# A new plan of buffers for the weight stream: three more buffers out of the descriptor scratch, twelve slots loaded early

## The chip, the cores and the metric

The kernel runs on the 8 cores of one Trainium2 chip. Each core has its own engines (TensorE or PE, VectorE or DVE, ScalarE or ACT, GpSimd or POOL, SyncE or SP), its own SBUF and 16 DMA engines. All 8 run the same program; they do not talk to each other. The metric is the device time in microseconds (us) of the slowest core, as the median of several executions. Before the change it is 680.99 us (three runs, 679.1 to 681.92).

## The reference, cut to what matters

One sequence of 256 tokens, 1,024 channels, float32, goes through two blocks.

```python
# first block: attention/retention mixer, then a convolved feed-forward
x = x + rms_norm(mix, norm_mix_post)
h = rms_norm(x, norm_ffn_pre)
u = causal_conv3(h @ w_up)              # 1024 -> 2 x 2816
x = x + rms_norm((gelu(gate) * val) @ w_down, norm_ffn_post)
# second block: HGRN2 (a gated linear attention) beside Hyena (a long filter by FFT)
q, zf, zb, inp, og, hy, gates = split(rmsnorm(x) @ w_in)
y_a = rmsnorm(hgrn2(silu(q), zf, zb, inp)) * silu(og) @ w_branch_a
x0, x1, v = split(short_conv(hy)); y_b = (x0 * fftconv(v * x1, filters)) @ w_branch_b
x = x + (sigmoid(g_a) * y_a + sigmoid(g_b) * y_b) @ w_out
# PEER: 8 heads, top 16 of 16,384 experts by product keys
s = (rmsnorm(x) @ w_q) . subkeys -> 16 experts per token and head
x = x + sum_k gelu(u[e_k] . x) * g_k * v[e_k];  out = rmsnorm(x)
```

## The kernel before

Every core computes the first block for all 256 tokens. In the second block it computes what all tokens need (the Hyena channels x1 and v, and the two decay projections) in full, and the rest for its own 32 tokens only.

**The weight stream.** All large weights lie in one DRAM tensor `stream` of slots of 128 x 2,048 floats; each slot is two *halves* of 128 x 1,024 floats, 512 KB. There are 17 slots up to the feed-forward (`W_FFN` = 17), 33 slots of the feed-forward, and from `W_SECOND` = 50 on the second block's: 8 `hyena`, 8 `decay` (these 16 are *full*: used for all tokens) and 44 *own* slots (`x0`, `query`, `gate_b`, `output_gate`, `gate_a`, `branch_b`, `value`, `branch_a`, `out` of 4 slots each, `peer` of 8), used for the core's 32 tokens. Halves of full slots and of the first block are split in two float32r parts: ACT rounds a half (`ring_hi`, L1744), POOL subtracts to get the rest (`ring_lo`, L1285), and PE multiplies with both. Halves of own slots are used as they are.

**Places.** A half lives in a place: places 0 to 5 are the ring, which all split halves go through in turn; 6 to 9 (`late_ring`) and 10 to 15 (`high_ring`) lie over `x`, `h_both` and `ring_hi`, free only after the last decay slot; from `ZONE` = 16 on they are 1,024-float units of the large tensor `big` (place 16 + n is unit n), which also holds all other intermediate data. `PLACES_OF` says where each own slot goes, `places()` fills the table, `free_from(h)` says after how many multiplied halves its place is free, and `DATA_GONE` adds waits where other data lay there.

**The queue.** SP issues every half in one fixed order, `ISSUED`, made by `issue_order()`: the first block's halves in order, with some *early* own halves put between them from half `2 * W_FFN + 7` = 41 on (one behind every fourth half), then each full slot followed by the own slots that `OWN_BEHIND` names. Before each half SP waits until `free_from(h)` halves have been multiplied and for what `data_gone(h)` names, so whatever SP waits for holds up all halves behind it:

```python
for h in ISSUED:
    if free_from(h):
        sp.wait_ge(S["half_multiplied"], free_from(h))        # L1271's release
    for name, value in data_gone(h):
        sp.wait_ge(S[name], value)                            # L1270
    sp.dma_start(raw_place(h), dram["stream"][h // 2, :, half(h)])...
```

Before the change 15 halves are early: `x0` 0 to 3 and `query` 0 to 2 whole, and the first half of `query` 3.

**PE's order** (`pe_second`) is: `hyena` n (two halves), each followed by the own slots of `BESIDE_HYENA[n]`; then `decay` 0 to 7 with an `output_gate` or `gate_a` slot behind each and Hyena's Fourier products between them; the last is `decay` 7, then `gate_a` 3. Then come the small chains for 32 tokens: `branch_b`, the attention levels, `value`, `branch_a`, `out`, `peer` 0 to 3, the first similarities, `peer` 4 to 7, the last similarities. One own slot is 16 rows of PE in the trace, 1.07 us.

**PEER.** DVE picks 16 of the 32 experts of each row from the first similarities (`experts(0)`; the first eight are written at L1133) and 16 from the last (`experts(1)`). POOL gathers the rows of `peer_u` and `peer_v`, 64 indirect DMAs of 512 KB each (L539). Before the first it waits for the last half of the stream and for the first eight experts; the first 16 gathers have tiles of their own, and the 17th needs the first tile back, which DVE frees with its first product (L1199), behind `experts(1)`.

```python
pool.wait_ge(arrived[arrives_at(last)[0]], 16 * loads(last))
for n, (table, k) in enumerate(GATHERS):
    pool.wait_ge(S["experts_ready"], k // 8 + 1)
    if last_user(n) is not None:
        pool.wait_ge(*used(*GATHERS[last_user(n)]))
    pool.indirect_dma_start(...)                              # L539
```

**The filter spectrum.** Hyena's filter is transformed in two parts: `filter_spectrum(0)` ahead of the feed-forward, `filter_spectrum(1)` behind it (PE, 16 products of 128 x 512); ACT copies them to `KR` and `KI` (L1772). `DF1` holds the matrix for it and `DFT` the one for the data.

## Time and profile before

| | |
|---|---|
| median of 3 runs | 680.99 us |
| profiled execution, its own time | 684.47 us |
| its span on the slowest core (core 3) | 682.7 us, 1.8 us less than its time |
| spans of all cores | 670.3 to 682.7 us |
| busy: PE, PE weight load | 558.4 (82%), 431.7 (63%) |
| busy: DVE, ACT, POOL | 354.2 (52%), 303.1 (44%), 395.0 (58%) |
| moved by DMA | 164.39 MB, mean 241 GB/s |

How to read it: times are us from the start of the span of core 3. By the timeline the first block's mixer runs to about 171, the feed-forward from 171 to 357, the eight hyena slots to about 437, the decays to 497, the small chains to about 566, and the gathers and their sums to the end. A "busy" PE is one with work in its pipe. The DMA share is the mean busy share of the 16 DMA engines; GB/s is what they moved.

### The profile page before, as it was taken

Reading aid. Unit: us, or ns where it says so; the run is one execution under the profiler, and the core shown is the slowest. Engines: PE = TensorE matmul, PEld = TensorE weight load, DVE = VectorE, ACT = ScalarE, POOL = GpSimd, SP = SyncE. Lnnn points to the kernel's source line nnn. Section 1 sums busy time; section 2 is a strip of 40 time slices with the busy share of each in tenths; the row PEclk is TensorE's granted clock in tenths of the full one; section 3 lists DMA queues with packets and bytes.
Section 4 is the critical chain, followed back from the end, with each engine's and each line's share of the span. In section 5 each row is a group of like instructions: output and inputs, shape, how many; then the busy total and the mean of one; then the engine's idle time right before and its main releaser. Section 6 shows DMA issues by size and latency. Waiting matters only on the chain.

```text
span 682.7 us, 10297 instructions; the slowest of 8 cores (670.3 to 682.7 us)
## 1 busy us (share of the span) xinstructions
PE 558.4 (82%) x4084; PEld 431.7 (63%) x4084; DVE 354.2 (52%) x739; ACT 303.1 (44%) x501; POOL 395.0 (58%) x224
## 2 busy tenths in 40 slices
PE   4899899999999999999999999999968661042325
PEld 3678698975988888888885677869835320010011
DVE  1363655824455556666656235579970154764340
ACT  3671575755646565555577455647323102020010
POOL 2979563165779798888782586647300007365730
PEclk9999999999999999999999999999979995555555
DMA  8779723174698989988967979949999969999993
GB/s 221 221 239 275 246 75 111 65 216 124 155 302 230 223 254 223 240 235 230 238 194 204 342 229 318 291 132 288 317 336 309 330 241 276 285 294 338 326 323 135
DMA packets 44356, 164.39 MB, mean 241 GB/s; under 512 B 5188, under 2 KB 5588, under 8 KB 43284
## 3 DMA queue, kind: packets, MB, share of 16 engines
q1 hardware_dynamic: 32532, 116.75, 58.4%
q0 software_dynamic: 11344, 44.36, 20.3%
q10 hardware_dynamic: 432, 2.62, 1.3%
q8 instruction: 33, 0.54, 0.3%
q14 instruction: 15, 0.12, 0.1%
HBM read 162.53 MB, written 1.18 MB: 240 GB/s over the span
## 4 chain that ended last, share of the span: by engine, by line
PE 65%; DMA 15%; DVE 9%; ACT 4%; issue 3%; another core or an unknown queue 1%; POOL 1%; POOLq 0%; SPq 0%; DVEq 0%; ACTq 0%
PE ps L1220 63%; DMA ring<-in_stream 5%; DMA big<-in_peer_v,big 3%; DMA late_ring<-in_stream 3%; DVE big L1199 3%; DMA high_ring<-in_peer_v,big 2%; DMA identity<-in_ident 1%; PE ps L1520 1%; ACT ring_hi L1744 1%; DVE ps L2266 1%; POOL ring_lo L1285 1%; ACT h_both L1757 1%; POOL big L539 1%; PE ps L1365 0%
## 5 line engine op out<-in xcount | busy, mean ns | idle before, releaser
L1285 POOL TENSOR_TENSOR ring_lo<-ring,ring_hi 128x1024 fp32r<-128x1024 f32 x128 | 307.0, 2423 | 139.1 <-ACT ring_hi L1744 138.7
L1220 PE MATMUL ps<-h_both,ring_hi 128*128 128x512 f32 (+1 forms) x800 | 219.6, 346 | 2.1 <-DVE h_both L2018 1.8
L1220 PE MATMUL ps<-big 128*32 128x256 f32 (+12 forms) x1356 | 138.4, 404 | 90.3 <-issue 43.1
L1744 ACT CAST ring_hi<-ring 128x1024 fp32r<-128x1024 f32 x128 | 132.4, 1051 | 89.9 <-DMA ring<-in_stream 89.6
L1220 PE MATMUL ps<-h_both,ring_lo 128*128 128x256 f32 x608 | 170.9, 281 | 0.0
L1220 PEld LDWEIGHTS ps<-big 128*32 128x32 f32 (+5 forms) x1356 | 71.2, 142 | 145.7 <-issue 79.2
L1220 PEld LDWEIGHTS ps<-h_both,ring_hi 128*128 128x128 f32 x800 | 137.9, 190 | 29.0 <-issue 9.4
L1220 PEld LDWEIGHTS ps<-h_both,ring_lo 128*128 128x128 f32 x608 | 115.3, 190 | 0.3
L1220 PE MATMUL ps<-ring_hi,h_both 128*128 128x512 f32 (+1 forms) x320 | 83.1, 344 | 0.9 <-POOL ring_lo L1285 0.9
L1220 PEld LDWEIGHTS ps<-ring_hi,h_both 128*128 128x128 f32 x320 | 56.4, 192 | 10.1 <-issue 2.5
L539 POOL DMA_INDIRECT big<-in_peer_u,big x32 | 30.2, 945 | 53.4 <-DMA late_ring<-in_stream 35.3
L1199 DVE CUSTOM_DVE_ANT_0 big<-big,ps 128x1024 f32<-128x1024 f32 x32 | 37.4, 1218 | 34.4 <-DMA big<-in_peer_u,big 28.5
L1220 PE MATMUL ps<-ring_lo,h_both 128*128 128x512 f32 (+1 forms) x160 | 54.5, 341 | 0.0
L2261 DVE SCALAR_TENSOR_TENSOR big<-ps,vecs,big 128x255 f32<-128x255 f32 (+1 forms) x88 | 36.3, 475 | 29.0 <-ACT big L1957 29.0
L942 ACT ACTIVATE big<-big,stat 128x8 f32<-128x8 f32 x4 | 1.2, 300 | 91.7 <-DVE big L1199 91.7
L2266 DVE TENSOR_TENSOR ps<-big 128x256 f32<-128x256 f32 x22 | 36.9, 1679 | 6.8 <-ACT big L1939 5.1
L539 POOL DMA_INDIRECT big<-in_peer_v,big x28 | 26.2, 936 | 20.0 <-PE ps L1220 10.8
L1220 PE MATMUL ps<-ring_hi,ffn_hi 128*128 128x512 f32 x88 | 34.6, 393 | 0.1
L1220 PE MATMUL ps<-ring_hi,ffn_lo 128*128 128x512 f32 x88 | 34.4, 391 | 0.0
L1220 PE MATMUL ps<-ring_lo,ffn_hi 128*128 128x512 f32 x88 | 34.3, 390 | 0.0
L1220 PEld LDWEIGHTS ps<-ring_lo,h_both 128*128 128x128 f32 x160 | 30.7, 192 | 3.1
L2252 DVE TENSOR_TENSOR ps<-ps,big 128x512 f32<-128x512 f32 x18 | 12.5, 697 | 38.0 <-ACT big L1953 37.9
(298 smaller groups left out, 618.5 us busy)
## 6 DMA issues: line engine op xcount, KB each, us to landing
ring<-in_stream SPq DMA_DIRECT2D x142, 512.0 KB, 6.0
big<-in_stream SPq DMA_DIRECT2D x64, 512.0 KB, 8.2
late_ring<-in_stream SPq DMA_DIRECT2D x8, 512.0 KB, 14.7
...
```

The lines of the kernel that those rows point to most:

```text
L539: pool.indirect_dma_start(TILES[TILE_OF[n]], None, dram["peer_" + table], bass.IndirectOffsetOnAxis(EXPERT_ROW[:, k:k + 1], 0)).then_inc(g ...
L942: A.activation(ACTS[:, 8 * b:8 * b + 8], DOTS[:, 8 * b:8 * b + 8], ACT.Gelu_apprx_tanh, scale=rstd).then_inc(S["picks_act"], 1)
L1199: V.tensor_tensor_reduce(out=u_rows, in0=u_rows, in1=ps[:, 6:8, :].rearrange("p a b -> p (a b)"), scale=1.0, scalar=0.0, op0=ALU.mult, op1 ...
L1220: return nc.tensor.matmul(out, lhsT, rhs, start=start, stop=stop, skip_group_check=True)
L1285: P.tensor_tensor(rest_place(h), raw_place(h), rounded_place(h).bitcast(fp32), ALU.subtract).then_inc(S["split_lo"], 1)
L1520: last = nc.tensor.transpose(ps[:, n // 4 if qt else u % 2, (n % 4) * 128:(n % 4 + 1) * 128], SM[:, u % 2, r, jt * 128:(jt + 1) * 128], id ...
L1744: A.copy(rounded_place(h), raw_place(h)).then_inc(S["split_hi"], 1)
L1757: A.activation(dst, src, ACT.Copy, scale=scale).then_inc(S["operand_hi"], 1)
L2252: V.tensor_tensor(sums, sums, CONV[:, i % 2], ALU.add).then_inc(S["columns_summed"], 1)
L2261: V.scalar_tensor_tensor(y, ffn_place(i, j)[:, 0:SEQ - s], vecs[:, bass.ds(col, 1)], y, ALU.mult, ALU.add).then_inc(S["ffn_tap"] if tap el ...
L2266: V.tensor_tensor(gated, CONV[:, i % 2, 0, :], CONV[:, i % 2, 1, :], ALU.mult).then_inc(S["ffn_product"], 1)
```

## The change

It gives the stream other places and another order, and moves other data out of their way.

- `big` grows from 32,768 to 35,840 floats a partition (units 32, 33 and 34), and the program is built with `dynamic_dma_scratch_size=4096` bytes a partition, the room for the descriptors of POOL's DMAs; `big` grows by 12,288 bytes.
- 24 halves are early, all of `x0`, `query` and `gate_b`, one behind every second half of the feed-forward from half 41 on. All 24 count on one semaphore (`x_second_loaded`), and PE waits for all of them before it uses the first.
- `PLACES_OF`, `OWN_BEHIND`, `DATA_GONE` and `TOGETHER` are new. The wait for `x_stored` leaves SP's queue; `ACT` and `DVE` wait for it instead before they write `X0T` and `X0_TAPS`.
- `BESIDE_HYENA` puts two slots behind `hyena` 0 and one behind the last.
- `KI`, the odd filter spectrum, moves to 4096, where the feed-forward's operands were; `DF1`, `DFT`, `own_h` and `window` move into `aux`. POOL therefore loads `DFT` later: behind the rests of `hyena` 0 and after `kernel_spectrum` 4, which `filter_spectrum(1)` signals.

Lines of the diff without their context:

```diff
...
-BESIDE_HYENA = [OWN_FIRST[a:b] for a, b in ((0, 1), (1, 3), (3, 4), (4, 6), (6, 7), (7, 9), (9, 10), (10, 12))]
+BESIDE_HYENA = [OWN_FIRST[a:b] for a, b in ((0, 2), (2, 4), (4, 5), (5, 7), (7, 9), (9, 10), (10, 11), (11, 12))]
...
-PLACES_OF = {("x0", 0): zone(7, 8), ("x0", 1): zone(20, 21), ("x0", 2): zone(14, 15), ("x0", 3): zone(11, 31),
...
-DATA_GONE = ((("query", 3), 1, "xn_transposed", 12), (("gate_b", 2), 0, "x_stored", 16), (("gate_b", 2), 0, "xn_ready", 6),
-             (("gate_b", 1), 0, "kernel_spectrum", 4), (("branch_b", 0), 0, "spectrum_product", 2),
-             (("branch_b", 3), 0, "y_spectrum", 1), (("out", 3), 0, "keys_ready", 8))
-OWN_BEHIND = {("hyena", 2): [("gate_b", 0), ("gate_b", 2), ("gate_b", 1), ("query", 3)], ("hyena", 4): [("gate_b", 3)],
-              ("hyena", 6): slots("output_gate", 2), ("hyena", 7): [("output_gate", 2)], ("decay", 0): [("output_gate", 3)],
-              ("decay", 1): [("gate_a", 0)], ("decay", 2): [("gate_a", 1)], ("decay", 3): [("gate_a", 2)],
-              ("decay", 5): [("gate_a", 3), ("branch_b", 0)], ("decay", 6): [("branch_b", 1)],
-              ("decay", 7): slots("branch_b", 4)[2:] + [slot for name in ("value", "branch_a", "out") for slot in slots(name, 4)]
-              + slots("peer", 8)}
+PLACES_OF = {("x0", 0): zone(7, 8), ("x0", 1): zone(9, 10), ("x0", 2): zone(14, 15), ("x0", 3): zone(11, 31),
+             ("query", 0): zone(16, 17), ("query", 1): zone(26, 27), ("query", 2): zone(28, 29), ("query", 3): zone(30, 34),
+             ("gate_b", 0): zone(20, 21), ("gate_b", 1): zone(0, 1), ("gate_b", 2): zone(32, 33), ("gate_b", 3): zone(18, 19),
+             ("output_gate", 0): zone(10, 11), ("output_gate", 1): zone(2, 3), ("output_gate", 2): zone(14, 15),
+             ("output_gate", 3): zone(26, 27), ("gate_a", 0): zone(16, 17), ("gate_a", 1): zone(28, 29),
+             ("gate_a", 2): zone(23, 30), ("gate_a", 3): zone(32, 33), ("branch_b", 0): zone(18, 19),
+             ("branch_b", 1): zone(2, 3), ("branch_b", 2): zone(14, 15), ("branch_b", 3): zone(6, 7),
+             ("value", 0): zone(24, 25), ("value", 1): zone(16, 17), ("value", 2): zone(28, 29), ("value", 3): zone(23, 30),
+             ("branch_a", 0): zone(32, 33), ("branch_a", 1): (0, 1), ("branch_a", 2): (2, 3), ("branch_a", 3): (4, 5),
+             ("out", 0): (6, 7), ("out", 1): (10, 11), ("out", 2): (12, 13), ("out", 3): (14, 15),
+             ("peer", 0): zone(0, 1), ("peer", 1): zone(2, 3), ("peer", 2): zone(6, 7), ("peer", 3): zone(24, 25),
+             ("peer", 4): zone(16, 17), ("peer", 5): (0, 1), ("peer", 6): (2, 3), ("peer", 7): (4, 5)}
+EARLY = [slot for slot in slots("x0", 4) + slots("query", 4) + slots("gate_b", 4)]
+DATA_GONE = ((("gate_b", 1), 0, "kernel_spectrum", 2), (("output_gate", 1), 0, "kernel_spectrum", 4), (("gate_a", 2), 0, "xn_transposed", 12),
+             (("branch_b", 3), 0, "spectrum_product", 2), (("value", 0), 0, "y_spectrum", 1), (("peer", 0), 0, "keys_ready", 8))
+OWN_BEHIND = {("hyena", 2): [("output_gate", 1)], ("hyena", 4): [("output_gate", 2), ("output_gate", 0)],
+              ("hyena", 5): [("gate_a", 0)], ("hyena", 6): [("output_gate", 3), ("gate_a", 1)], ("hyena", 7): [("gate_a", 2)],
+              ("decay", 1): [("gate_a", 3)], ("decay", 2): [("branch_b", 0)], ("decay", 4): [("branch_b", 1)],
+              ("decay", 5): [("branch_b", 2), ("branch_b", 3)],
+              ("decay", 7): [slot for name in ("value", "branch_a", "out") for slot in slots(name, 4)] + slots("peer", 8)}
...
-    if PLACE[h] in zone(7, 8, 20, 21, 28, 29, 14, 15, 11, 31, 16, 17, 26, 27, 18):
+    if PLACE[h] in [place for slot in EARLY for place in PLACES_OF[slot]]:
-    early = own_halves("x0", 4) + own_halves("query", 4)[:7]
+    early = [h for slot in EARLY for h in slot_halves(slot)]
-        n, odd = divmod(h - (2 * W_FFN + 7), 4)
+        n, odd = divmod(h - (2 * W_FFN + 7), 2)
...
-TOGETHER = ([[p] for p in range(RING)] + [[p, p + 1] for p in range(RING, ZONE, 2)]
-            + [zone(*units) for units in ((16, 17), (18, 23), (2, 3), (4, 5), (28, 29), (14, 15), (12, 13, 6, 7), (26, 27, 24, 25))])
-NARRIVED = len(TOGETHER) + 1
+TOGETHER = ([[p] for p in range(RING)] + [[6, 7], [10, 11], [12, 13], [14, 15]]
+            + [zone(*units) for units in ((16, 17), (2, 3), (28, 29), (14, 15), (6, 7), (26, 27, 24, 25), (23, 30), (32, 33),
+                                          (18, 19), (10, 11, 0, 1))])
+NARRIVED = len(TOGETHER)
...
-    if h in own_halves("x0", 4):
-        return len(TOGETHER), 8
+    if (SECOND[h // 2 - W_SECOND] if h >= 2 * W_SECOND else None) in EARLY:
+        return len(TOGETHER), 2 * len(EARLY)
...
-    return (before // together + 1) * together
+    return (before // together + 1) * together + (n == len(TOGETHER))
...
-        arrived = [ctx.enter_context(nc.semaphore(f"slot_arrived_{n}")) for n in range(NARRIVED)]
+        arrived = [ctx.enter_context(nc.semaphore(f"slot_arrived_{n}")) for n in range(NARRIVED)] + [S["x_second_loaded"]]
...
-        big = sb("big", [128, 32768])
+        big = sb("big", [128, 35840])
...
-        KR, KI = area(24576, 2, D), area(0, 2, D)
+        KR, KI = area(24576, 2, D), area(4096, 2, D)
...
-        DF1 = area(9776, 4, 256)
+        DF1 = aux[:, 1280:2304].rearrange("p (a b) -> p a b", a=4)
...
-        X0T, X0_TAPS = area(20480, 512), area(21504, 3, KC, OWN)
+        X0T, X0_TAPS = area(13056, 512), area(12288, 3, KC, OWN)
-        DFT = area(30720, 4, 128)
+        DFT = aux[:, 1280:1792].rearrange("p (a b) -> p a b", a=4)
-        LF = Z(1, KC, SEQ)
+        LF = Z(0, KC, SEQ)
-        X_AGAIN = Z(0, TOK, D)
-        GBT, OGT, QTOK, GAT = (area(19456 + 256 * n, 2, 128) for n in range(4))
-        FO_AT, E_AT = 31232, 31744
+        X_AGAIN = Z(2, TOK, D)
+        GBT, OGT, QTOK, GAT = (area(34816 + 256 * n, 2, 128) for n in range(4))
+        FO_AT, E_AT = 22528, 31744
-        X0O = area(23056, KC, OWN)
+        X0O = area(23040, KC, OWN)
...
-        X2, XG2, JUNK = area(30720, 2, 128), area(31744, 2, 128), area(30976, 256)
+        X2, XG2, JUNK = area(23296, 2, 128), area(31744, 2, 128), area(32000, 256)
...
-        SK, QTOK2 = Z(11, 2048), area(15360, 2, 2, 128)
+        SK, QTOK2 = late_ring[:, 2:4, :].rearrange("p a b -> p (a b)"), area(15360, 2, 2, 128)
...
-        own_h, window = area(2048 * 11, KC, OWN), area(2048 * 11 + 256, KC, WINDOW)
+        own_h = aux[:, 1792:2048].rearrange("p (c t) -> p c t", c=KC)
+        window = aux[:, 2048:2320].rearrange("p (c t) -> p c t", c=KC)
...
+            rests(2 * W_FFN + 6, 2 * SLOT["hyena", 1])
+            pool.wait_ge(S["kernel_spectrum"], 4)
-            rests(2 * W_FFN + 6, 2 * SLOT["hyena", 4])
+            rests(2 * SLOT["hyena", 1], 2 * SLOT["hyena", 4])
...
+            act.wait_ge(S["x_stored"], 16)
...
+            dve.wait_ge(S["kernel_spectrum"], 4)
...
+                    dve.wait_ge(S["x_stored"], 16)
...
-    nc = bacc.Bacc("TRN2", target_bir_lowering=False, num_devices=CORES)
+    nc = bacc.Bacc("TRN2", target_bir_lowering=False, num_devices=CORES, dynamic_dma_scratch_size=4096)
```

## Rows read from the trace of the kernel before

**Rows 1.** Chain of waits that ended last, in order of time: start, length, what.
```profile
367.69 70.06 PE ps L1220 x496
...
542.53 19.30 DMA late_ring<-in_stream
```
**Rows 2.** Windows, feed-forward, chains, gathers: busy us (x instructions) per engine, clock, DMA share, GB/s.
```profile
225.00:250.00 25.00, 25.00 (x131) 21.21 (x130) 15.77 (x29) 16.58 (x25) 21.71 (x9) 1.00 0.90 233
...
500.00:557.00 57.00, 42.95 (x684) 24.94 (x688) 15.96 (x60) 10.01 (x26) 1.61 (x3) 0.91 0.99 320
563.00:672.00 109.00, 29.96 (x241) 10.30 (x244) 51.80 (x130) 9.18 (x14) 59.30 (x64) 0.52 0.96 306
```
**Rows 3.** Tile `ring`, window 190 to 357: its instructions and its DMAs' landing.
```profile
L1285 POOL TENSOR_TENSOR ring_lo<-ring,ring_hi x60: 2389/2408/2613, 189.4 to 356.1; 128x1024 fp32r<-128x1024 f32 x60
L1744 ACT CAST ring_hi<-ring x60: 1031/1052/1057, 193.8 to 354.5; 128x1024 fp32r<-128x1024 f32 x60
...
DMA to landing us min/median/max: 4.6/5.7/9.3
```
**Rows 4.** Timeline of SP, 250 to 282: two early halves in a row.
```profile
268.68 0.84 SPq L1271 DMA_DIRECT2D big<-in_stream  x1
...
279.97 0.43 SPq L1271 DMA_DIRECT2D big<-in_stream  x1
```
**Rows 5.** Windows: one stretch of the hyena slots.
```profile
406.00:434.00 28.00, 28.00 (x236) 22.10 (x236) 16.59 (x30) 16.75 (x24) 16.69 (x7) 1.00 0.99 322
```
**Rows 6.** Waits of SP, 340 to 560: who for whom, total, times, longest.
```profile
SPq L1270 <- DMA residual<-big: 11.7, 1, 11.7
```
**Rows 7.** Timeline of PE, 345 to 372: the filter spectrum behind the feed-forward.
```profile
357.52 7.03 PE L1220 MATMUL ps<-big 128*128 128x512 f32 x16
```
**Rows 8.** Timeline of SP, 456 to 497: first and last two of eleven rows.
```profile
456.62 4.88 SPq L1271 DMA_DIRECT2D big<-in_stream  x4
...
487.81 0.80 SPq L1271 DMA_DIRECT2D big<-in_stream  x2
496.38 0.80 SPq L1271 DMA_DIRECT2D late_ring<-in_stream  x2
```
**Rows 9.** Windows of the last decays and of the end of the stream.
```profile
456.60:488.60 32.00, 32.00 (x278) 26.73 (x274) 31.39 (x29) 18.89 (x28) 18.36 (x9) 1.00 0.93 282
488.60:496.40 7.80, 7.80 (x84) 6.74 (x85) 7.52 (x21) 1.66 (x5) 0.00 (x0) 1.00 0.99 312
496.40:562.10 65.70, 46.10 (x732) 26.07 (x734) 22.76 (x88) 12.65 (x32) 1.61 (x4) 0.92 0.93 307
```
**Rows 10.** Timeline of PE, 545 to 563: the `peer` slots, idle before in brackets.
```profile
550.38 0.64 PE L1220 MATMUL ps<-ring,big 128*32 128x256 f32 x8 [1.27 <-DMA ring<-in_stream]
...
561.88 1.07 PE L1220 MATMUL ps<-late_ring,big 128*32 128x256 f32 x16 [1.41 <-DMA late_ring<-in_stream]
```
**Rows 11.** Timeline of POOL: the first and the 17th gather.
```profile
562.09 0.99 POOL L539 DMA_INDIRECT big<-in_peer_u,big  x1 [35.26 <-DMA late_ring<-in_stream]
...
590.73 0.94 POOL L539 DMA_INDIRECT big<-in_peer_u,big  x1 [9.49 <-DVE big L1199]
```
**Rows 12.** Timeline of DVE: the experts, and the first gathered row's product.
```profile
556.96 0.17 DVE L1133 CAST big<-big 128x8 uint32<-128x8 f32 x1
...
565.75 0.30 DVE L1147 MAX8 big<-ps 128x8 f32<-128x128 f32 x1 [1.43 <-PE ps L1220]
...
588.73 1.21 DVE L1199 CUSTOM_DVE_ANT_0 big<-big,ps 128x1024 f32<-128x1024 f32 x1
```
**Rows 13.** Timeline of DVE, 464 to 490: two equal products of Hyena's spectrum.
```profile
466.12 5.28 DVE L1043 TENSOR_TENSOR ps<-big 128x2048 f32<-128x2048 f32 x1
...
476.21 2.37 DVE L1043 TENSOR_TENSOR ps<-big 128x2048 f32<-128x2048 f32 x1
```
**Rows 14.** Timeline of POOL, 464 to 490: two subtractions of the split.
```profile
464.47 4.76 POOL L1285 TENSOR_TENSOR ring_lo<-ring,ring_hi 128x1024 fp32r<-128x1024 f32 x2
```
**Rows 15.** The page's DMA queues: packets, MB, share.
```profile
q0 software_dynamic: 11344, 44.36, 20.3%
```

11 lines of the change are left out of this document (removed).

## The prediction, written before the changed kernel was run

> **What bounds the kernel now.** I read the chain of waits in order of time first. From 367.7 to 437.7 it is PE alone [rows 1]; then comes a mixture of PE, DVE and ACT, and from 542.5 on a DMA: `late_ring<-in_stream`, 19.3 us. The windows say the same. In the feed-forward PE is busy 25 of 25 us while the DMA engines move 233 GB/s; from 500 to 557 PE is at 43 of 57 us and the DMA engines are full, share 0.99 at 320 GB/s; in the gathers they are full again, 0.96 at 306 [rows 2]. So bytes are cheap before 440 and dear after 500, and what counts is the hand-over: the end of the stream and the first gather. POOL issues the first gather at 562.09, after an idle of 35.26 us that ends with the last `late_ring` half [rows 11], while the eight experts it needs were written at 556.96 [rows 12]. From there on bytes bind: 64 gathers of 0.524 MB are 33.6 MB, at 306 GB/s 110 us, which is the 563 to 672 of the window.
>
> **More early halves.** 24 instead of 15, so 9 halves, 4.72 MB, move from behind the feed-forward into it. Its pace is PE's: from one early half to the next SP takes 279.97 - 268.68 = 11.29 us, four halves of 2.82 us each [rows 4]. Before, 5 halves in 11.3 us are 232 GB/s; after, 3 in 5.64 us are 279 GB/s, for the 48 halves from 41 to 88. Can the DMA engines carry it? In a stretch of the hyena slots, with all engines at work and PE never idle, they carried 322 GB/s [rows 5]. Can the ring? A half is asked for when the one six places before it has been multiplied and is needed five halves later, 14.1 us. Of these its landing takes 5.7 (at most 9.3), the rounding 1.05 and the subtraction 2.41 [rows 3]: 9.2 in the median, 12.8 in the worst case. A second early half puts at most one more transfer, 0.524 / 0.320 = 1.6 us, ahead of a half. 12.8 + 1.6 is just over 14.1, so single stalls of under 1 us are possible; I count 0, and the other end is among the rivals.
>
> **SP's wait for `x_stored`** goes. It held SP 11.7 us [rows 6], but the ring halves behind it came in time: PE ran on without a gap [rows 1]. Removing it gives 0; it could only give something if `hyena` 3 had come late. The new waits for the same store on ACT and DVE stand ahead of `X0T` and `X0_TAPS`, which come long after it; 0.
>
> **Moved data.** `KI` is written by the same ACT copies after the same products, over operands that no one reads any more: 0. `own_h`, `window` and `DF1` are the same instructions at other addresses: 0. PE's wait for all 24 early halves at once is met: half 88 is asked for (88 - 34) x 2.82 = 152 us after the start of the feed-forward, 171, so at 323, and PE uses the first after 367.7. `BESIDE_HYENA` only reorders slots, where PE is the bound and their sum stays: 0. `DFT` is now loaded behind `kernel_spectrum` 4, at 357.52 + 7.03 = 364.55 [rows 7]. Queued behind it on POOL are the subtractions of `hyena` 1, for which PE waits; it needs them after two products and two slots, at 367.7 + 2 x 2.8 + 2 x 1.07 = 375.4 at the earliest, and they can be there at 364.6 + 0.6 + 2.4 = 367.6: 7.8 us are left, 0. But one subtraction now lies at 365 to 368, beside DVE's norm, which is on the path. Of two equal DVE products one took 5.28 us, the other 2.37 [rows 13], and the long one began within POOL's two subtractions of 464.47 [rows 14]. 
>
> **The end of the stream, where the gain is.** Behind the last decay slot SP sends 32 halves in either plan: before from `branch_a` 0 on, at 496.38 [rows 8]; after also from `branch_a` 0 on, since its place is `gate_a` 3's, multiplied at about 496.9. The early halves take nothing from these 32. What they take is the backlog ahead of them. From 496.4 to 562.1 the DMA engines moved 65.7 x 307 = 20.17 MB [rows 9]. Asked for in that time were 32 halves (16.78 MB) and POOL's three tables (0.13, 0.26 and 1.05, so 1.44 MB), 18.22 MB. The other 1.95 MB were still under way at 496.4, although SP had asked for nothing since 488.6 [rows 8]. From 456.6 to 488.6 SP asks for 22 halves; in the new order it is 16: `branch_b` 2 and 3, `decay` 6 and 7, `value` 0 to 3. That is 3.15 MB less, where 282 to 312 GB/s are moved either way [rows 9]. Last come `value` 2, POOL's reload of the residual (1 MB) and `value` 3, 3.15 MB from about 480 on: 10.1 us at 312, and `value` 3, asked for at 487.8 as now, lands about 6 us later. So the DMA engines are empty by about 494, begin again some 2 us after `branch_a` 0 is asked for at 496.9 (of the shortest landing, 4.6 us [rows 3], 1.6 are the bytes; of the other 3.0 I count two thirds ahead of them), and need 18.22 MB / 307 = 59.3 us: done at 558.2, 3.9 us earlier than now. I take 307 as it is the rate of this very stretch. At the 320 of rows 2 it is 555.8; at the 282 of rows 9 it is 563.5, 1.4 later than now.
>
> **What is late next.** PE waited 1.27 us for `peer` 3's second half and 1.41 for `peer` 7 [rows 10]. With all landings 3.9 earlier the first wait goes, and the first eight experts come some 1.5 earlier, at 555.5; so the stream still decides the first gather, at 558.2 + 0.2, 3.7 us earlier. DVE is through with the first experts at 565.75 - 1.43 = 564.3 now [rows 12], 562.8 then, and starts on the last ones 2.9 earlier. They run to 588.73, 23.0 us beside POOL's first 16 issues, and only then may the 17th gather go; POOL had been idle 9.49 us [rows 11, 12]. The bytes of the first 16, 8.4 MB, last 27 us, about as long, so the shift of what follows lies between DVE's 2.9 and the bytes' 3.7. I take 3.3. `peer` 7's halves now arrive singly (places 4 and 5) and PE can start one before the last lands: 0.5 us at most, hidden by DVE.
>
> **The sum:** 0 up to 496, -3.3 behind it. The profiled execution took 684.47 us, its span 682.7; it becomes 681.2. The median of the runs is 3.5 below the profiled one, 680.99, and becomes 677.7.
>
> **The rivals.**
> *No gain.* The 32 halves run at a lower rate once the backlog is gone: at 18.22 / 63.2 us = 288 GB/s the stream ends at 562.1 as now. For it: 282 over the 32 us just before [rows 9]. Against it: 320 in rows 2. 681.
> *More gain.* At 320 the stream ends at 555.8, and the experts, at 555.5, are the next bound: 6.3 us for the first gather, less for DVE. 675.
> *Slower, by the feed-forward.* If 233 GB/s at a share of 0.90 [rows 2] are a real load, the engines are full at 259 GB/s, and 3 halves take 6.07 us, not 5.64: 0.43 x 24 = 10.4 us. The ring's lead takes some of it, 14.1 - 9.2 = 4.9 us in the median, 1.3 in the worst case, which leaves 5.5 to 9.1; with the tail's gain 683.2 to 686.8, and I write 685. It decides from the point where 279 GB/s are more than the engines give in the feed-forward. Against it stand rows 5.
> *Slower, by POOL's descriptors.* `big` takes 12,288 bytes of the scratch and 4,096 are left. POOL's queue moved 11,344 packets [rows 15], 709 on each of 16 engines, 8 a gather. If less room made POOL wait for older gathers, its 1.21 us a gather would grow; at 2.0 the 48 later ones would take 96 us instead of the 82 that their bytes take: 14 more, 692. 
> *Slower, by collisions of POOL and DVE*, the 2.9 us above with the tail's gain lost behind it: 684.
>
> **How the numbers follow.** The forecast 0.48 (its own range 675.5 to 679.5), no gain 0.18, more gain 0.12, feed-forward 0.14, descriptors 0.05, collisions 0.03. A measurement of this kernel can tell about 0.5%, 3.4 us, from no change. Faster, below 677.6: 0.26 of the forecast and all of "more gain", 0.38. Within: 0.22 of the forecast and 0.18, 0.40. Slower, above 684.4: mostly the last three, 0.22. The range that leaves out at most 2 in 10 is 672.5 to 684.5.
>
> **What would show it.** In the feed-forward, between 200 and 320, the rate rises from 233 to about 280 GB/s with PE still at 25 of 25; a wait of PE for `ring_lo` there speaks for the first slower rival. SP no longer waits for the store. Between 493 and 498 the DMA share falls well below 1. POOL's first gather comes at about 558 on this core, still behind a stream half, and the 17th at about 587. The gathers keep their 1.21 us an issue. I am wrong if the first gather stays at 562 with a DMA share of 1 before 496, for then the backlog was not what I removed, and if the feed-forward ends later than 357.

## The result, and the profile after

The changed kernel is slower by 0.9%. Over 14 executions its median is 689.52 us (683.68 to 699.76), that of the kernel before 682.25 over 14; the ratio is 1.0088, with a 95% interval of 1.0053 to 1.0123. In some executions of every kernel the cores of one die run at a lower clock and the time is longer, and all ratios here leave these out. Forecast were 677.7 us and a range of 672.5 to 684.5, so both the sign and the range were missed.

The profiled execution took 688.93 us, its slowest core 686.4. First the spans of all cores of the changed kernel:

```profile
core: us from the first to the last instruction, mean granted TensorE clock
core 0: 677.3 us, clock 0.901
core 1: 678.4 us, clock 0.897
core 2: 686.4 us, clock 0.905
core 3: 681.5 us, clock 0.903
core 4: 677.5 us, clock 0.907
core 5: 682.6 us, clock 0.906
core 6: 674.2 us, clock 0.906
core 7: 679.6 us, clock 0.910
```

Core 3, on which the prediction was worked out, is 1.2 us *faster* than before (682.7), and that for a reason that the plan did not bring ("The 17th gather" below). The time is made by another core. So the comparison has to be made on all eight. I cut each core's span at marks of PE and POOL that both kernels have: the first product of the feed-forward, its last, the first of `hyena` 0, the transposes behind `output_gate` 0, the first small product of the attention chains, and the first and last gather. Stages in us:

| stage | before | after | which cores of after |
|---|---|---|---|
| feed-forward, mean (longest core) | 187.7 (189.6) | 187.9 (191.8) | core 2 is the longest, core 4 has 190.6 |
| to `hyena` 0 (filter spectrum, norm) | 10.3 | 12.5 | 12.8 to 13.0 on seven, 10.1 on core 6 |
| `hyena` 0 to the transposes | 70.1 | 71.9 | 70.8 to 73.6 |
| transposes to the attention chains | 64.1 | 64.1 | equal on all |
| from there to the first gather (the tail) | 60.6 | 58.6 | 57.5 to 60.3 |
| first to last gather | 92.0 | 91.8 | |
| mean span | 677.4 | 679.7 | |

Two stages grew, by 2.2 and 1.8 us; the tail shrank by 2.0 where 3.3 were forecast; and two cores, 2 and 4, lost time in the feed-forward. One by one:

**The norm ahead of `hyena` 0.** Timelines of core 3 of the changed kernel, one row of DVE, two of POOL, four of PE (start, length, what; idle before in brackets):

```profile
364.28 3.19 DVE L2018 TENSOR_SCALAR big<-big,stat 128x1024 f32<-128x1024 f32 x1 [0.27 <-ACT stat L1773]
...
364.00 0.55 POOL L515 DMA_DIRECT2D aux<-in_dft  x1 [6.13 <-PE ps L1227]
364.57 2.34 POOL L1292 TENSOR_TENSOR ring_lo<-ring,ring_hi 128x1024 fp32r<-128x1024 f32 x1
...
367.53 1.75 PE L1372 MATMUL ps<-identity,big 128*128 128x128 f32 x8 [2.89 <-DVE big L2018]
369.54 0.77 PE L1227 MATMUL ps<-h_both,ring_hi 128*128 128x512 f32 x1 [0.26 <-DVE h_both L2025]
...
370.32 0.63 PE L1227 MATMUL ps<-h_both,ring_hi 128*128 128x512 f32 x1
...
371.43 0.40 PE L1227 MATMUL ps<-h_both,ring_hi 128*128 128x512 f32 x1
```

The same scaling took 0.76 us before:

```profile
364.90 0.76 DVE L2011 TENSOR_SCALAR big<-big,stat 128x1024 f32<-128x1024 f32 x1 [0.27 <-ACT stat L1766]
```

POOL had been held by the new wait for `kernel_spectrum` and began just when DVE scaled the second half of the tokens. PE waited 2.89 us for the scaling, where before it waited 0.29 on this core and 0.45 to 0.47 on six others. Then it ran the first products at 0.63 us, where they took 0.44 before and take 0.40 once the clock is back: the clock had gone from 1.00 to its lower level, as the windows of the same core say (busy time and count of each engine, clock, DMA share, GB/s):

```profile
363.00:367.50 4.50, 1.64 (x10) 0.86 (x8) 4.00 (x4) 0.83 (x3) 2.89 (x2) 1.00 0.79 257
367.50:369.50 2.00, 1.75 (x8) 1.35 (x8) 0.59 (x2) 1.46 (x5) 0.00 (x0) 0.57 0.93 186
369.50:371.30 1.80, 1.76 (x5) 1.57 (x6) 1.80 (x6) 1.80 (x6) 0.00 (x0) 0.53 0.86 344
371.30:375.00 3.70, 3.70 (x23) 3.21 (x22) 2.58 (x11) 3.49 (x5) 0.30 (x1) 1.00 0.20 63
```

The scaling takes 2.8 to 3.3 us on seven cores; on core 6 it stays at 0.75, and that is the core with the short stage. On cores 1 and 4 the lower clock lasts longest and reaches far into `hyena` 0; a window of core 1:

```profile
365.30:372.00 6.70, 5.94 (x19) 5.10 (x20) 4.97 (x16) 6.50 (x12) 0.79 (x1) 0.50 0.55 136
```

So part of what the next stage lost belongs here too.

**The hyena slots.** Core 3 of the changed kernel, DVE, POOL and PE ahead of `output_gate` 0:

```profile
432.13 2.61 DVE L1008 TENSOR_TENSOR big<-big,vecs 128x256 f32<-128x256 f32 x1
434.66 2.62 DVE L1009 TENSOR_TENSOR big<-big 128x256 f32<-128x256 f32 x1
...
426.89 10.11 POOL L1292 TENSOR_TENSOR ring_lo<-ring,ring_hi 128x1024 fp32r<-128x1024 f32 x4 [1.64 <-ACT ring_hi L1751]
...
441.15 1.07 PE L1227 MATMUL ps<-big,aux 128*32 128x256 f32 x16 [1.87 <-DVE big L987]
```

Before, the first of the three small operations on `x0`'s columns (L1001 then) took 0.41 us and lay between POOL's subtractions; now two of them meet a row of four, and DVE comes 4.4 us later to the work behind them, the sums of `hyena` 7 for which PE waits. Five cores, 3 to 7, wait 0.8 to 1.9 us there, and on each of them two of the three operations take 2.5 us or more; on cores 0 and 1 one does and on core 2 none, and they do not wait. Core 0 of the kernel before has two long ones as well, and is the only one there with a wait (0.57 us). The waits are 0.7 us on the mean core, so less than half of the 1.8 that the stage grew. The rest is on the cores whose clock was still low from the norm: core 1 has no wait and needs 72.5 us.

**The feed-forward.** Windows of 190 to 215 us, first core 2 of the changed kernel, then core 3 of the kernel before; both cores began the feed-forward late, at 172.4 and 171.0:

```profile
190.00:200.00 10.00, 10.00 (x69) 9.28 (x68) 6.51 (x8) 4.19 (x7) 6.38 (x3) 1.00 0.98 274
200.00:215.00 15.00, 11.51 (x56) 9.64 (x55) 7.69 (x14) 7.33 (x12) 10.75 (x6) 0.89 0.89 302
```

```profile
190.00:200.00 10.00, 9.85 (x61) 8.63 (x61) 3.44 (x5) 4.92 (x8) 6.29 (x3) 1.00 0.98 334
200.00:215.00 15.00, 14.68 (x78) 12.15 (x77) 10.57 (x19) 9.10 (x15) 15.00 (x7) 1.00 0.88 226
```

PE loses 3.5 of 15 us there, in one wait, and the clock falls. The timelines of ACT, DVE and PE of core 2 show where the wait comes from: ACT waits 5.0 us for a ring half and so comes late to the feed-forward's own work (206.74), DVE waits for that, and PE for DVE's `ffn_lo`.

```profile
205.79 1.05 ACT L1751 CAST ring_hi<-ring 128x1024 fp32r<-128x1024 f32 x1 [5.04 <-DMA ring<-in_stream]
...
207.19 2.36 DVE L2273 TENSOR_TENSOR ps<-big 128x256 f32<-128x256 f32 x1 [4.29 <-ACT big L1946]
...
210.51 0.50 PE L1227 MATMUL ps<-h_both,ring_hi 128*128 128x512 f32 x1 [3.50 <-DVE ffn_lo L2281]
```

The landing of the ring halves by the view of the tile, same core; the slowest of them is this one, asked for at 193.06:

```profile
DMA to landing us min/median/max: 4.2/5.8/12.7
```

Core 3 had 9.3 for the slowest before [rows 3]. Between 190 and 340 us the slowest landing of a core was 6.8 to 10.4 us before, 8.4 on the mean of the eight, and is 8.5 to 13.0 now, mean 10.2; the medians are 5.1 to 6.0 and 5.8 to 6.2. The rate rose about as forecast: between 200 and 320 us core 3 moved 273 GB/s at a DMA share of 0.95, before 237 at 0.90.

**The end of the stream.** Windows of core 3 of the changed kernel, and below them SP's last issues there:

```profile
460.00:480.00 20.00, 20.00 (x167) 15.94 (x167) 19.75 (x14) 13.64 (x19) 13.52 (x6) 1.00 0.78 242
480.00:496.00 16.00, 16.00 (x164) 13.47 (x163) 15.49 (x28) 7.48 (x13) 6.98 (x4) 1.00 0.89 291
496.00:506.00 10.00, 5.82 (x57) 5.04 (x55) 6.56 (x19) 2.44 (x5) 0.00 (x0) 0.92 0.67 201
506.00:556.00 50.00, 39.86 (x608) 23.57 (x612) 10.84 (x37) 9.33 (x24) 1.61 (x3) 0.81 0.99 332
556.00:564.70 8.70, 8.06 (x120) 4.97 (x116) 4.49 (x24) 0.95 (x3) 0.00 (x0) 1.00 0.22 87
```

```profile
501.45 0.80 SPq L1278 DMA_DIRECT2D big<-in_stream  x2
502.30 3.48 SPq L1278 DMA_DIRECT2D ring<-in_stream  x6
```

This half of the forecast came about. The backlog is gone: 0.89 and 0.67 of the DMA engines' time instead of 0.93 to 0.99 [rows 9]. Both kernels have 32 halves left at the same point, here at 501.45, which is 4.8 us ahead of the attention chains; it was 5.4 before. The stream is practically through by 556. Against the start of the attention chains its last half lands 4.6 us earlier on this core and 2.6 on the mean of the eight (57.8 us for 60.4). But the first gather of this core gains little, because it is no longer the stream that releases it:

```profile
564.74 0.99 POOL L543 DMA_INDIRECT big<-in_peer_u,big  x1 [28.78 <-DVE big L1140]
```

Against [rows 11] the releaser has changed from a DMA to DVE's first experts; so it has on core 5, while on the other six the stream's last half still releases it. The experts were written at 563.77, that is 57.5 us after the start of the attention chains (506.26); before it was 556.96 [rows 12] after 501.79, 55.2. On this core the arithmetic had become slower by 2.3 us, although PE waits for no half in it any more; on the mean of the eight the experts come as late as before (56.2 us behind the start of the chains, 56.1 before). Its largest piece is 160 products in a row; on PE's timeline and in windows, the changed kernel first:

```profile
523.26 14.90 PE L1227 MATMUL ps<-big 128*128 128x256 f32 x160 [0.66 <-ACT big L902]
...
523.20:530.00 6.80, 6.74 (x32) 4.92 (x32) 0.00 (x0) 1.43 (x3) 0.00 (x0) 0.63 0.98 300
530.00:538.00 8.00, 8.00 (x129) 5.46 (x128) 0.00 (x0) 2.37 (x5) 1.61 (x3) 1.00 1.01 345
```

```profile
516.50:529.00 12.50, 12.41 (x160) 8.71 (x160) 0.00 (x0) 3.79 (x8) 1.61 (x3) 1.00 1.00 319
```

The same 160 products take 12.4 us at a clock of 1.00 and 14.9 where it begins at the lower of its two levels.

**The 17th gather.** The prediction took DVE's 23.0 us from the experts of 565.75 to the first product [rows 12] as their price, for which POOL had been idle 9.49 us ahead of the 17th gather [rows 11]. About half of that is idle time: a timeline of DVE, core 3 of the kernel before, has waits of up to 3.1 us between steps of the last experts, without a releaser on this core. The same chain takes 11.3 us on core 5. Below it POOL's 17th gather on core 3 of the changed kernel:

```profile
578.36 0.30 DVE L1163 MAX8 big<-ps 128x8 f32<-128x128 f32 x1 [2.57 <-remote]
```

```profile
584.37 0.94 POOL L543 DMA_INDIRECT big<-in_peer_u,big  x1 [0.27 <-DVE big L1206]
```

It did not have to wait here, and came 19.6 us behind the first instead of 28.6. That is not the new plan's doing, as far as the profiles show: in each of the 14, whatever the kernel, the 17th gather waits 5 to 20 us on two to four cores of one die, and from the first gather to the end these cores need 119.5 us on the mean, the others 116.7. Before it was cores 1 to 3, after it is 5 and 7. In 13 of 14 profiles the slowest core is one of them; the exception is the changed kernel, whose slowest is core 2, with the long feed-forward. What DVE waits for there is open.

### The profile page after: what moved, and what is told of

Its sections match the earlier page's. It is cut to its first block, busy times and chain, and to the rows that moved or that the text cites. A ratio compares the mean times of both kernels' runs of the same rounds, so it can differ in the third digit from the quotient of the medians.

```text
span 686.4 us, 10300 instructions; the slowest of 8 cores (674.2 to 686.4 us)
## 1 busy us (share of the span) xinstructions
PE 558.7 (81%) x4084; PEld 434.0 (63%) x4084; DVE 362.6 (53%) x739; ACT 303.2 (44%) x501; POOL 396.9 (58%) x224
## 3 DMA queue, kind: packets, MB, share of 16 engines
q0 software_dynamic: 11344, 44.36, 19.6%
## 4 chain that ended last, share of the span: by engine, by line
PE 56%; DMA 22%; DVE 10%; ACT 5%; issue 4%; POOL 2%; SPq 0%; DVEq 0%; POOLq 0%; ACTq 0%
PE ps L1227 53%; DMA big<-in_peer_u,big 6%; DMA ring<-in_stream 6%; DMA big<-in_stream 4%; DMA high_ring<-in_peer_v,big 3%; DMA big<-in_cmp_values 2%; ACT ring_hi L1751 1%; POOL big L543 1%; DMA identity<-in_ident 1%; DVE ps L2273 1%; PE ps L1527 1%; DVE big L1206 1%; DVE ps L2241 1%; ACT h_both L1764 1%; PE ps L1480 1%
## 5 line engine op out<-in xcount | busy, mean ns | idle before, releaser
L1227 PE MATMUL ps<-h_both,ring_hi 128*128 128x512 f32 (+1 forms) x800 | 222.1, 349 | 5.6 <-DVE ffn_lo L2281 4.1
L1227 PE MATMUL ps<-big 128*32 128x256 f32 (+13 forms) x1052 | 93.6, 393 | 86.8 <-DMA big<-in_peer_v,big 77.1
L1227 PEld LDWEIGHTS ps<-big 128*32 128x32 f32 (+6 forms) x1052 | 54.3, 149 | 122.5 <-issue 51.4
L1227 PEld LDWEIGHTS ps<-ring_hi,h_both 128*128 128x128 f32 x320 | 55.5, 189 | 10.5 <-issue 3.0
L2273 DVE TENSOR_TENSOR ps<-big 128x256 f32<-128x256 f32 x22 | 44.3, 2015 | 16.8 <-ACT big L1946 15.4
L1227 PE MATMUL ps<-big,aux 128*32 128x256 f32 (+2 forms) x368 | 47.2, 430 | 0.0
## 6 DMA issues: line engine op xcount, KB each, us to landing
big<-in_cmp_values POOLq DMA_DIRECT2D x2, 1024.0 KB, 12.4
```

The source lines that it names most:

```text
L1227: return nc.tensor.matmul(out, lhsT, rhs, start=start, stop=stop, skip_group_check=True)
L2273: V.tensor_tensor(gated, CONV[:, i % 2, 0, :], CONV[:, i % 2, 1, :], ALU.mult).then_inc(S["ffn_product"], 1)
```

## The experiments

Theory A: the loss is two new collisions of DVE and POOL, at the norm and in the hyena slots. Theory B: it is the density of early halves in the feed-forward. They don't exclude each other. Each ratio is to the kernel before, executed on the same chip beside it.

**1. `dft_later`.** The load of `DFT`, with its wait, goes behind the rests of `hyena` 2.

```diff
-            rests(2 * W_FFN + 6, 2 * SLOT["hyena", 1])
+            rests(2 * W_FFN + 6, 2 * SLOT["hyena", 3])
             pool.wait_ge(S["kernel_spectrum"], 4)
             pool.dma_start(DFT..., dram["dft"]...)
-            rests(2 * SLOT["hyena", 1], 2 * SLOT["hyena", 4])
+            rests(2 * SLOT["hyena", 3], 2 * SLOT["hyena", 4])
```

> The changed kernel, with POOL's load of the DFT table moved from behind hyena 0's rests to behind hyena 2's (so that it no longer stands between two rests beside the norm). Theory A (the loss is two new waits of PE, at the norm and ahead of output_gate 0): the second scaling of the norm is back at 0.76 us from 3.2, the stage between the last FFN product and hyena 0 falls from 12.8 to 10.4 us on nearly all cores, the rest of the stages stays, and the time falls by some 2.5 us, to a ratio of about 1.005 with the kernel before. Theory B (the loss is denser DMA traffic in the feed-forward, which hits the slowest core): the norm is shorter all the same but the slowest core hardly moves, ratio 1.008.

Measured: 686.38 us, ratio 1.0058 (1.0036 to 1.0081). The stage is 10.3 us on the mean and at most 10.5. The row of the timeline of DVE, core 3:

```profile
361.35 0.75 DVE L2018 TENSOR_SCALAR big<-big,stat 128x1024 f32<-128x1024 f32 x1 [0.27 <-ACT stat L1773]
```

So the collision at the norm is shown, cause and size, and the hyena stage went with it, from 71.9 to 71.0 us, as the clock is at 1.00 again on all cores where it begins. Averaged over the executions, the mean core falls from 678.9 to 676.7; the ratio falls from 1.0088 to 1.0058, with intervals that overlap. And the profile shows B as well: four cores now have a feed-forward over 189.6 us, up to 191.9, three of them over 191.

**2. `two_behind`.** `BESIDE_HYENA` ends with two own slots behind `hyena` 7.

```diff
-... (0, 2), (2, 4), (4, 5), (5, 7), (7, 9), (9, 10), (10, 11), (11, 12) ...
+... (0, 2), (2, 4), (4, 5), (5, 7), (7, 8), (8, 9), (9, 10), (10, 12) ...
```

> The changed kernel, with own slots shared over the hyena slots so that two stand behind hyena 7 as before (and one behind hyena 4). Theory A: the idle time of PE of 0.8 to 1.9 us ahead of output_gate 0 goes, the stretch from hyena 0 to the transposes falls from 71.8 to about 70.5 us, and the time by 1 to 1.5 us, ratio 1.006. Theory B: no change of the time beyond 0.3%.

Measured: 690.11 us, ratio 1.0125 (1.0085 to 1.0165). The wait ahead of the slots behind `hyena` 7 stays, 0.4 to 2.6 us on six cores, and the stage is 72.4 us, not 70.5. My reason for the wait, too little cover behind the last hyena slot, fell. The timeline of core 3 of this kernel showed the reason that replaced it, DVE beside a row of POOL subtractions:

```profile
425.93 2.60 DVE L1008 TENSOR_TENSOR big<-big,vecs 128x256 f32<-128x256 f32 x1
428.46 2.62 DVE L1009 TENSOR_TENSOR big<-big 128x256 f32<-128x256 f32 x1
...
420.69 10.11 POOL L1292 TENSOR_TENSOR ring_lo<-ring,ring_hi 128x1024 fp32r<-128x1024 f32 x4 [1.80 <-ACT ring_hi L1751]
```

**3. `both`.** The two edits together.

> The changed kernel with both edits: DFT load behind hyena 2's rests, and two own slots behind hyena 7. Theory A: norm 10.4, hyena stage 70.5, so 3.5 to 4 us less than the changed kernel, ratio 1.002 to 1.004 with the kernel before; the tail from the last gate_a step to the first gather stays 2 us shorter than before, so the profile's mean span is about 676 (before 677.4). Theory B: ratio still 1.006 or more.

Measured: 687.95 us, ratio 1.0077 (1.0040 to 1.0115). The norm is 10.4, the hyena stage 71.1, the mean span 676.3, 1.1 below that of before as Theory A had it; but the slowest core is at 686.7, and three cores need 190.6 to 194.3 us for the feed-forward. The slowest is the one with 194.3, and its 17th gather waited 11.2 us as well, so this profile does not put all of it down to Theory B.

**4. `dense_early`.** The kernel *before*, with its own 15 early halves twice as dense; no other difference.

```diff
-        n, odd = divmod(h - (2 * W_FFN + 7), 4)
+        n, odd = divmod(h - (2 * W_FFN + 7), 2)
```

> The kernel before, with its 15 early halves issued behind every second half of the feed-forward's stream instead of every fourth (same bytes, same places, only closer together and so earlier). Theory A: the feed-forward stays 187.7 us on the mean of the cores, ratio 1.000 within 0.3%. Theory B: the ring's halves land later beside it (5.7 us before), some cores wait for the ring, the feed-forward is 1 to 4 us longer on the slowest core, ratio 1.003 to 1.006.

Measured: 686.08 us, ratio 1.0056 (1.0030 to 1.0082). That one number costs nearly 4 us. Norm and hyena stage are as before (10.3 and 70.0), the feed-forward is 188.8 on the mean and 192.9 on core 5, where the timeline of PE has

```profile
200.49 0.76 PE L1220 MATMUL ps<-h_both,ring_hi 128*128 128x512 f32 x1 [3.03 <-POOL ring_lo L1285]
...
242.71 0.50 PE L1220 MATMUL ps<-h_both,ring_hi 128*128 128x512 f32 x1 [1.47 <-ACT ring_hi L1744]
```

Both releasers are the split of a ring half, so it is the ring that comes late. Theory B is shown, and it is not only the slowest core's: averaged over the executions compared, the mean core is at 678.1 for 675.9 and the slowest at 683.8 for 680.1.

**5. `x0_behind`.** `dft_later`, and DVE's three operations on `x0`'s columns behind `hyena` 7.

```diff
-                if s == 6:
+                if s == 7:
                     dve.wait_ge(S["x0_ready"], 1)
                     V.tensor_tensor(X0_TAPS[:, 0], ...
```

> The changed kernel with the DFT load moved (as dft_later) and DVE's three products of x0's columns (0.4 us each, 2.6 us when POOL subtracts beside them) put behind hyena 7's product instead of hyena 6's. Theory A2 (PE's wait ahead of output_gate 0 comes from these products, which meet a run of three or four POOL subtractions): no wait over 0.6 us is left there, the stretch from hyena 0 to the transposes falls from 71.6 to 70.1 us on every core, against dft_later 1 to 1.5 us less on the mean of the cores; the feed-forward stays as uneven as in dft_later, so the ratio is 1.003 to 1.006. Rival (PE waits there because only one own slot stands behind hyena 7): the wait stays.

Measured: 683.72 us, ratio 1.0024 (1.0001 to 1.0047). The hyena stage is 69.9 to 70.3 us on all eight cores, and no wait for DVE over 0.4 us is left in it. DVE still meets POOL (timeline of core 4),

```profile
429.71 2.51 DVE L1010 TENSOR_TENSOR big<-big 128x256 f32<-128x256 f32 x1
```

but nobody waits for it there. This settles the second collision. Averaged over the executions compared, the mean span of a core is 674.6 against 675.4 for before beside it, the slowest core's 681.3 against 680.2: the work is shorter and the slowest core later.

**6. `spread`.** `dft_later` with 16 early halves, one behind every fourth half from half 37 on, and `gate_b` loaded behind `hyena` 2 and 3. `TOGETHER` follows: `gate_b` 0's places 20 and 21 are counted with 6 and 7.

```diff
-EARLY = [slot for slot in slots("x0", 4) + slots("query", 4) + slots("gate_b", 4)]
+EARLY = slots("x0", 4) + slots("query", 4)
...
-        n, odd = divmod(h - (2 * W_FFN + 7), 2)
+        n, odd = divmod(h - (2 * W_FFN + 3), 4)
...
-OWN_BEHIND = {("hyena", 2): [("output_gate", 1)],
+OWN_BEHIND = {("hyena", 2): [("gate_b", 0), ("gate_b", 1), ("gate_b", 2), ("output_gate", 1)], ("hyena", 3): [("gate_b", 3)],
```

> dft_later with 16 of the 24 early halves in the feed-forward, one behind every fourth half as before, and gate_b's eight behind hyena 2 and 3. Theory B (two of three issues being stream and one own load leaves the ring no reserve, and cores that start the feed-forward late lose 3 to 6 us to it): the feed-forward is 187.7 us on the mean and under 190 us on every core, also the late ones, and the time is 3 to 4 us less than dft_later's 686.4, ratio 1.000 to 1.002. Rival (the slower feed-forward has another cause, as the smaller descriptor scratch): no core is helped, ratio 1.006.

Measured: 687.18 us, ratio 1.0087 (1.0067 to 1.0107). Half right. The feed-forward is what was expected and better, 186.3 us on the mean and 186.8 on the longest core. Core 2, which began at 171.2, has in the windows

```profile
190.00:200.00 10.00, 10.00 (x63) 9.05 (x63) 6.86 (x13) 6.30 (x10) 8.01 (x4) 1.00 0.99 335
200.00:215.00 15.00, 15.00 (x82) 12.65 (x80) 10.56 (x19) 9.84 (x15) 14.48 (x7) 1.00 0.89 242
```

But the hyena stage is 74.3 us where it was measured, with waits for DVE (L987) of 0.9 to 3.4 us on every core, up to two of them, and the next stage, to the attention chains, is 65.2 instead of 64.1. The `x0` operations still stood in the old place here, and with the loads moved they cost more.

**7. `three`.** `spread` and `x0_behind` together.

> The changed kernel with all three edits: DFT load behind hyena 2's rests, x0's products behind hyena 7, 16 early halves one in four. If the three causes add up: norm 10.3, hyena stage 70.1, feed-forward even, tail 1 to 2 us shorter than before; time 679 to 681, ratio 0.996 to 1.000. If the tail's gain goes with the early halves, 1.000 to 1.002.

Measured: 682.06 us, ratio 1.0003 (0.9978 to 1.0028). Feed-forward 186.7, norm 10.4, hyena stage 70.7 (three cores still wait 0.8 to 1.7 us there), tail 57.8. With three edits no loss is left that the runs can tell, but the kernel before is not beaten: 674.4 against 675.4 on the mean core, 679.8 against 680.2 on the slowest.

**8. `small_scratch`.** The kernel before, built with `dynamic_dma_scratch_size=4096`.

> The kernel before with nothing but the smaller scratch for POOL's descriptors (4096). Every theory but that of the descriptors: ratio 1.000 within 0.3%, the stretch from the first gather to the last 72.8 us. The rival of the descriptors: POOL's gathers wait for space, that stretch is 5 us longer or more, ratio 1.007 or more.

Measured: 685.03 us, ratio of the executions compared 1.0025 (0.9993 to 1.0057). The stretch from the first expert product to the last gather is 72.6 us (72.8 before). No cost of the smaller scratch was found; up to 0.6% isn't excluded by the ratio, 5 us in the gathers is by the profile.

**9. `three_beside`.** `three` with the kernel before's `BESIDE_HYENA`.

> The kernel three (DFT load later, x0's products behind hyena 7, 16 early halves one in four) with the own slots shared over the hyena slots as before: 1, 2, 1, 2, 1, 2, 1, 2 instead of 2, 2, 1, 2, 2, 1, 1, 1. Theory (PE's waits of 0.8 to 1.7 us inside the hyena stage of three, on three cores, come from own slots standing too early in the order, so that hyena 5 and 6 have less cover): they go, the stage is 70.0 us on all cores instead of 70.7, ratio 0.996 to 0.999. Rival (chance): same as three, 1.000.

Measured: 687.67 us, ratio 1.0067 (1.0035 to 1.0099). Wrong: a wait of 0.5 to 2.8 us near 420 us is now on all cores. The feed-forward is even (186.5, one core 188.8). The `x0` operations take 0.4 us here on all cores, so it is not their collision. On core 0 ACT had waited 6.9 us for a ring half just ahead of it. Which own slot stands behind which hyena slot matters, but not as I thought, and I have no rule for it.

**10. `dense_late`.** `x0_behind` with the dense stretch 10 stream halves later.

```diff
-        n, odd = divmod(h - (2 * W_FFN + 7), 2)
+        n, odd = divmod(h - (2 * W_FFN + 17), 2)
```

> The kernel x0_behind with all 24 early halves again behind every second half, but beginning 10 stream halves (some 30 us) later. Theory B1 (the stream is short of reserve only while a core that began late catches up, at 190 to 215 us): no PE wait over 1.5 us and no core over 188.5 us in the feed-forward, ratio 1.000. Theory B2 (density itself): the waits move to 230 to 260 us and one to three cores still take 189 to 193 us, ratio 1.002 or more.

Measured: 689.53 us median, ratio of the executions compared 1.0057 (1.0017 to 1.0096). Neither version holds. The waits at 190 to 215 are gone and none came at 230 to 260; instead six cores wait 1.2 to 1.8 us at about 350 for the last chunks. That is not the density: in the kernel before six cores wait 0.7 to 1.8 us at the same place, and in both kernels the early halves reach to half 97, while the changed kernel's end at 87. The feed-forward is 187.6 on the mean and at most 189.9, as before (187.7 and 189.6). So B1 is right on where the large waits come from. The ratio of 1.0057 is not explained by the feed-forward; in the profile the slowest core, 688.3, is one whose 17th gather waited 16.5 us.

**11 and 12. `short_peers` and `short_peers_before`.** `x0_behind` and the kernel before, each with only an eighth of each of the 16 `peer` halves loaded and old data in the rest, so that the stream can't set the end.

```diff
-                sp.dma_start(raw_place(h), dram["stream"][h // 2, :, half(h)])...
+                part = 128 if h >= 2 * SLOT["peer", 0] else HALF
+                sp.dma_start(raw_place(h)[:, 0:part], dram["stream"][h // 2, :, half(h)][:, 0:part])...
```

> The kernel x0_behind with only an eighth of each of the 16 peer halves loaded (the rest of the places keeps old data), so that the stream ends some 24 us sooner. If the tail of the changed kernel was still set by the stream, the stretch from the last gate_a step to the first gather falls from 57.9 by 10 us or more; if the arithmetic of the own slots had become its bound, it falls by under 3 us. I expect 55 to 56.5 us, and a time 2 us lower.

> The kernel before with the same cut of its 16 peer halves to an eighth. The stretch from the last gate_a step to the first gather is then the arithmetic alone: 55 to 56.5 us as in short_peers, from 60.8 before, so that 4 to 5 us was all that any earlier stream could give.

Measured: 685.74 us, ratio 1.0025 (0.9992 to 1.0057), and 681.15 us, ratio 0.9954 (0.9918 to 0.9990). In both, DVE's experts release the first gather on every core. From the attention chains to the first gather `short_peers` needs 52.5 to 61.3 us, 57.9 on the mean, just what `x0_behind` needs. In the kernel before the same cut brings the tail from 60.6 to a mean of 56.0 (52.1 to 60.1). So an earlier stream was worth 4.6 us at most, and the new plan is at its arithmetic already. That I expected, but not that this arithmetic would take longer under the new plan, 57.9 for 56.0. One profile each can't fix these sizes: `small_scratch`, whose plan is that of before, has a tail of 59.1. What separates 52.5 from 61 is again the clock; timelines of PE, `short_peers`, core 2 and then core 3:

```profile
512.14 12.45 PE L1227 MATMUL ps<-big 128*128 128x256 f32 x160 [0.80 <-ACT big L902]
...
522.47 14.95 PE L1227 MATMUL ps<-big 128*128 128x256 f32 x160 [0.66 <-ACT big L902]
```

**The feed-forward over all kernels.** From the profiles of before, after and the runs but `dense_late`, cores taken together:

```
                                        cores  mean us  longest  190 us or more
early half behind every fourth half        48    186.8    189.6    0
  of these, began at 169.5 us or later      7    186.5    187.3    0
behind every second half, from half 41     56    188.7    194.3   15
  of these, began at 169.5 us or later     12    191.1    194.3   10
```

The first group is before, `small_scratch`, `spread`, `three`, `three_beside` and `short_peers_before`; the second after, `dft_later`, `two_behind`, `both`, `x0_behind`, `short_peers` and `dense_early`. A core that comes late to the feed-forward loses nothing with one early half in five issues and 4.6 us with one in three (191.1 for 186.5). It is late already, and the time of the kernel is that of the slowest core. But an even feed-forward alone does not make the cores even: `spread` and `three_beside` have one, and their slowest core is 6.7 and 6.9 us above the mean, averaged over the executions.

## Why the prediction was wrong, point by point

- **More early halves: 0.** This step failed. I judged the rate by the mean, 279 GB/s asked for and 322 carried elsewhere [rows 5], and the ring by a landing of at most 9.3 us and 1.6 more; anything over 10.6 makes PE wait. The landings reached 13.0 us on one core and 12.7 on another. Just behind 190 us, where a core is still catching up, the DMA engines are at 0.98 in both kernels, and the second early half falls into that stretch. The cost over all kernels is 1.9 us on the mean core (188.7 - 186.8) and 4.6 on a late one; the one profile of the changed kernel shows it on two cores, of which one is its slowest. In the time the density alone costs the kernel before 0.56% (`dense_early`), but from `x0_behind` to `three`, where it is taken out, the ratio moves by 0.2% only, within the intervals. My rival "slower, by the feed-forward" named the right mechanism; it had a cost of 5.5 to 9.1 us on every core, where the runs show a few us on some, and a chance of 0.14.
- **One core.** The whole sum was made on core 3, one of the three whose 17th gather waited; its 23.0 us of DVE went into the tail as a price, and the 17th gather was forecast at 587, after a wait. It came at 584.4 without one, and on the mean core the gathers changed by 0.2 us. For a program whose time is the slowest of 8 cores, the forecast needed a term for unevenness: averaged over the executions compared, the changed kernel's mean core is at 678.9 us and its slowest at 685.5, 6.6 apart; before they are at 675.4 to 675.9 and 680.1 to 680.2, 4.2 to 4.8 apart.
- **The moved `DFT` load: 0.** I had the bounds, 0 to 2.9 us, and took the wrong end. Measured are 2.2 us of stage on the mean core, and behind it products at the lower clock (on core 3 three pairs in 1.89 us instead of 1.21, on cores 1 and 4 more); of the 1.8 us that the hyena stage grew, some 1.1 are this. The reason I gave, that most of the norm's DVE work reads PSUM, was no reason: one instruction on the path that doesn't is enough, the 0.76 us scaling from `big` to `big`. The rival of collisions had this mechanism and a chance of 0.03. By the Trainium skill, SBUF — State Buffer, section "Who interferes with whom", `tensor_scalar` is among the operations that can take the pair of ports shared with GpSimd, and a blocked one stops fully. The trace agrees in the length: 3.19 us instead of 0.76, with POOL's 0.55 and 2.34 us beside it. Which of the two was issued first it does not settle, since it shows the scaling as begun 0.29 us before the subtraction.
- **`BESIDE_HYENA` only reorders: 0.** The hyena stage was no longer free of waits: 0.8 to 1.9 us ahead of `output_gate` 0 on five cores, 0.7 on the mean. `x0_behind` shows that the collision of the `x0` operations is the cause; that `BESIDE_HYENA` brought it is not shown, as the load of `DFT` and the order of the stream moved too. "PE is the bound there" was true of every engine's busy time, but DVE's lead was smaller than 2 x 2.2 us, the price of two collisions.
- **SP's wait for `x_stored`: 0.** No run took it alone; the waits of SP show it gone, and nothing in the stages speaks of a gain.
- **The end of the stream: -3.9, the first gather -3.7, the tail -3.3.** The backlog, the 32 halves left and the emptier DMA engines came as worked out. On the mean core the stream's end came 2.6 earlier, on core 3 4.6. The term that failed is "the first eight experts come some 1.5 earlier": against the chains' start they came 0.1 later on the mean core, 2.3 on core 3. The gain of the tail was 2.0, and `short_peers_before` puts the most it can be at 4.6.
- **The clock of PE** stood in none of the terms. It takes part in the losses behind the norm's wait and behind the wait in the feed-forward (0.89 over the 15 us), and takes from the tail's gain in the attention chains.
- **Descriptors.** The rival is refuted in the size that I gave it.

The parts add up on the mean core: norm 2.2 + hyena stage 1.8 - tail 2.0 + feed-forward 0.2 + a start of the feed-forward 0.6 later (167.4 for 166.8) - 0.5 in and behind the gathers is the 2.3 us between the profiles. Undone one after the other they give ratios of 1.0088, 1.0058, 1.0024 and 1.0003. Neighbouring intervals overlap, so the single steps are known from the stages better than from the times. The later start of the feed-forward and the gathers are differences between two executions, not effects of an edit.

Left open: why the clock falls in the attention chains more often under the new plan (a clock of 0.54 to 0.77 from 10 to 25 us behind their start, on five of eight cores of `x0_behind` and six of `short_peers`, against one of eight before and two of `short_peers_before`). On each of these cores PE had waited 1.15 to 2.8 us with no releaser shown, behind three products; the other cores of the four kernels waited 1.15 us or less there. This holds for the old plan too, so the wait goes with the low clock, and what is open is why the new plan has it more often. Open too are DVE's waits ahead of the 17th gather, and why the ring half comes late in the hyena slots of `three_beside`.
